# A two-layer diffusion backbone on 8 cores: two buffer sets exchanged, the tokens' reload moved, and squares of 13 norms added on VectorE

**Profiler page.** How to read it: one execution, slowest core, us unless ns; L and a number is a source line. 1 busy time by engine, 2 the same in 40 slices (tenths; PEclk the granted TensorE clock), 3 DMA queues, 4 the chain that set the end, 5 groups by cost and what they waited for, 6 DMA issues and landing times.

```text
span 1518.8 us, 22114 instructions; the slowest of 8 cores (1503.6 to 1518.8 us)
## 1 busy us (share of the span) xinstructions
PE 1457.6 (96%) x7197; PEld 683.8 (45%) x7197; DVE 894.4 (59%) x1304; ACT 644.1 (42%) x861; POOL 194.1 (13%) x353
## 2 busy tenths in 40 slices
PE   5987999999999899999999999999999999999997
PEld 4453545444444345344444444444444444444444
DVE  1687777756768646543329947629945435543446
ACT  2695887667777315450121126732035014201023
POOL 4201112112121210011101110011100000101000
PEclk9998999999999999999999999999999999999999
DMA  9996459457356894357455344341424436964303
GB/s 177 173 192 100 102 90 185 74 101 113 65 93 111 180 160 75 70 97 125 86 103 97 64 84 72 56 82 30 70 48 84 78 55 132 185 120 79 75 1 111
DMA packets 50063, 151.68 MB, mean 100 GB/s; under 512 B 5410, under 2 KB 11298, under 8 KB 49444
## 3 DMA queue, kind: packets, MB, share of 16 engines
q0 software_dynamic: 45184, 133.32, 50.8%
q1 hardware_dynamic: 4772, 16.96, 3.3%
HBM read 270.94 MB, written 8.42 MB: 184 GB/s over the span
## 4 chain that ended last, share of the span: by engine, by line
PE 84%; DMA 8%; issue 4%; ACT 2%; DVE 2%; POOL 0%; DVEq 0%; ACTq 0%; POOLq 0%
PE pb L864 37%; PE pb L879 18%; PE pb L729 5%; PE pb L799 4%; PE pb L779 4%; PE pb L615 3%; PE pb L547 2%; PE pb L682 2%; DMA ringF<-ffn_u 2%; DMA ringM<-lru_w_out 2%; PE pb L582 2%; PE pb L634 2%; PE pb L835 1%; DMA ringF<-modw 1%; PE pb L696 1%
## 5 line engine op out<-in xcount | busy, mean ns | idle before, releaser
L864 PE MATMUL pb<-h,ringF 128*128 128x512 bf16 x2624 | 585.0, 379 | 12.0 <-DMA ringF<-ffn_u 9.8
L864 PEld LDWEIGHTS pb<-h,ringF 128*128 128x128 bf16 x2624 | 254.4, 98 | 322.4 <-issue 21.1
L879 PE MATMUL pb<-FS,ringF 128*128 128x512 bf16 x1312 | 294.3, 381 | 0.0
L987 ACT ACTIVATE tff<-pb 128x512 f32<-128x512 f32 x176 | 104.8, 595 | 434.1 <-PE pb L864 427.5
L1393 DVE SCALAR_TENSOR_TENSOR tff<-tff,pb 128x512 f32<-128x512 f32 x176 | 120.6, 685 | 196.9 <-ACT tff L987 196.5
L1404 DVE SCALAR_TENSOR_TENSOR x_fm<-pb,modT,x_fm 128x512 f32<-128x512 f32 x200 | 149.0, 749 | 111.9 <-PE pb L879 110.1
L879 PEld LDWEIGHTS pb<-FS,ringF 128*128 128x128 bf16 x1312 | 127.6, 98 | 153.4 <-issue 5.2
L1397 DVE TENSOR_TENSOR FS<-tff,pb 128x512 bf16<-128x512 f32 x176 | 120.6, 685 | 74.8 <-PE pb L864 72.8
L938 ACT ACTIVATE h<-x_fm 128x1024 bf16<-128x1024 f32 x76 | 77.0, 1048 | 120.1 <-DVE x_fm L1300 78.6
L1155 DVE SCALAR_TENSOR_TENSOR tmpn<-x_fm,amod,rstd 128x512 f32<-128x512 f32 x120 | 86.6, 746 | 31.3 <-ACT rstd L950 26.6
L964 ACT ACTIVATE h<-tmpn,modT 128x512 bf16<-128x512 f32 x120 | 83.3, 718 | 36.7 <-DVE tmpn L1155 36.5
(11 more groups left out here) (205 smaller groups left out, 1484.1 us busy)
## 6 DMA issues: line engine op xcount, KB each, us to landing
ringF<-ffn_g POOLq DMA_DIRECT2D x45, 512.0 KB, 6.1
ringF<-ffn_u POOLq DMA_DIRECT2D x45, 512.0 KB, 6.8
ringF<-ffn_d POOLq DMA_DIRECT2D x36, 512.0 KB, 7.2
ringF<-modw POOLq DMA_DIRECT2D x34, 512.0 KB, 8.4
x_fm<-xin SPq DMA_DIRECT2D x4, 2048.0 KB, 13.5
yout<-x_fm SPq DMA_DIRECT2D x12, 512.0 KB, 3.8
ringM<-lru_in POOLq DMA_DIRECT2D x20, 256.0 KB, 5.7
ringF<-ffn_d POOLq DMA_DIRECT2D x12, 384.0 KB, 5.9
```

Of the source, the lines that this page charges most:

```text
L864: mm = e.matmul(banks[b], lhsT=wv[:, kc, u.j % 2 * 128:(u.j % 2 + 1) * 128], rhs=h[:, kc, tsl(u.tt)], start=(kc == 0), stop=(kc == KC - 1))
L879: mm = e.matmul(banks[b], lhsT=wv[:, jj, u.m % 2 * 128:(u.m % 2 + 1) * 128], rhs=FS[:, jj, tsl(u.tt % 2)], start=(jj == 0), stop=(jj == u. ...
L987: e.activation(out=tff[:, 1 + u.n % 3, :], in_=banks[u.use % 4], func=AF.Tanh, scale=0.5).then_inc(S["f_tanh"], 1)
```

**Starting point.**

| what | value |
|---|---|
| time, median of 3 runs | 1523.35 us (1520.74 to 1548.87) |
| the profiled execution: its time, its span | 1520.41 us, 1518.8 us |
| spans of the eight cores | 1503.6 to 1518.8 us |
| TensorE busy | 1457.6 us (96%) |
| VectorE busy | 894.4 us (59%) |
| ScalarE busy | 644.1 us (42%) |
| GpSimd busy | 194.1 us (13%) |
| chain that ended last, by engine | TensorE 84%, DMA 8%, issue 4%, ScalarE 2%, VectorE 2% |

**Computes.**

```
def rmsnorm(x, g):
    y = xf * lax.rsqrt(jnp.mean(xf * xf, axis=-1, keepdims=True) + EPS)
    return (y * g.astype(jnp.float32)).astype(x.dtype)
...
for i in range(DEPTH):                     # 2 layers
    hp = rmsnorm(xp, norm_mix[i]) * (1.0 + mp[:, 1]) + mp[:, 0]     # prompt; the same for the sample
    # layer 0: rglru_mixer (projection, conv of width 4, gates, two scans, output projection)
    # layer 1: chunk_mlp_mixer (projection, layernorm, mixing of 128 positions, output projection)
    xp = xp + mp[:, 2] * op
    hp = rmsnorm(xp, norm_ffn[i]) * (1.0 + mp[:, 4]) + mp[:, 3]
    xp = xp + mp[:, 5] * swiglu(hp, ffn_w_gate[i], ffn_w_up[i], ffn_w_down[i])
y_prompt = rmsnorm(xp, final_norm)
y_sample = rmsnorm(xs, final_norm)
```

**Change tried.** Three things. The sample's block c uses set `5 - c % 2` where it used `4 + c % 2`, so the last block leaves the space of the tokens in `x_fm` free, but for the gate weights. The reload of the sample's tokens is issued by the sync engine's queue after block 6 (its last quarter after the gates of block 7), where GpSimd's queue did it after block 7. And for norms 6 to 18 VectorE adds the eight bf16 squares in an fp32 accumulator, in the buffer `rstd` of that norm, writes the sum as two bf16 parts (high and rest) to `h`, and TensorE does two ones matmuls in place of eight. The order strings of all four engines are new; TensorE's has 581 filler turns (577 before) and VectorE's 104 turns C of the new generator.

```diff
@@ before()
-    return (1, 7) if c == 0 else None if c == 1 else (2, c - 2)
+    return None if c == 0 else (1, 7) if c == 1 else (2, c - 2)
...
+SUMMED = 6
...
@@ PLAN: the strings of pe, act, dve and pool
...
@@ set_of()
-            return SETS[c % 4 if r == 0 else c % 3 if r == 1 else 4 + c % 2]
+            return SETS[c % 4 if r == 0 else c % 3 if r == 1 else 5 - c % 2]
@@ pe_stats()
-            e.wait_ge(S["n_sq"], 4 * k + 4)
-            for kc in range(KC):
-                mm = e.matmul(banks[b], lhsT=onesB[:], rhs=h[:, kc, tsl(tt)], start=(kc == 0), stop=(kc == KC - 1))
+            if k >= SUMMED:
+                e.wait_ge(S["n_sp"], k - SUMMED + 1)
+            else:
+                e.wait_ge(S["n_sq"], 4 * k + 4)
+            parts = 2 if k >= SUMMED else KC
+            for kc in range(parts):
+                mm = e.matmul(banks[b], lhsT=onesB[:], rhs=h[:, kc, tsl(tt)], start=(kc == 0), stop=(kc == parts - 1))
@@ act_mixer()
-                        if (r, c) == (2, 1):
+                        if (r, c) == (2, 0):
@@ new on VectorE, woven in as C
+        def dve_sums(e):
+
+            done = 0
+            for k in range(SUMMED, len(NORMS)):
+                tt, acc = NORMS[k][2], rstd[:, k % 2, :]
+                if NORMS[k - 2][0] < 2:
+                    e.wait_ge(S["n_tm"], n_t(k - 2, 7))
+                else:
+                    e.wait_ge(S["fin_ok"], 8 * (NORMS[k - 2][2] + 1))
+                for kc in range(1, KC):
+                    e.wait_ge(S["n_sq"], 4 * k + kc // 2 + 1)
+                    if kc > 1:
+                        e.wait_ge(S["n_ac"], done)
+                    e.tensor_tensor(out=acc, in0=h[:, 0, tsl(tt)] if kc == 1 else acc, in1=h[:, kc, tsl(tt)], op=ALU.add).then_inc(S["n_ac"], 1)
+                    done += 1
+                    yield
+                e.wait_ge(S["n_ac"], done)
+                e.tensor_copy(out=h[:, 0, tsl(tt)], in_=acc).then_inc(S["n_ac"], 1)
+                done += 1
+                e.wait_ge(S["n_ac"], done)
+                e.tensor_tensor(out=h[:, 1, tsl(tt)], in0=acc, in1=h[:, 0, tsl(tt)], op=ALU.subtract).then_inc(S["n_sp"], 1)
+                yield
@@ dve_front(), xevict()
-                        e.wait_ge(S["pads"], 5)
+                        e.wait_ge(S["pads"], 4 + c)
@@ pool_late()
-            for i in range(8):
-                tt, q = 2 + i // 4, i % 4
-                e.dma_start(out=x_fm[:, tt, 2 * q:2 * q + 2, :], in_=d_xin[tt][:, 2 * q:2 * q + 2, :]).then_inc(S["xq%d" % i], 16)
-                yield
@@ sync_all()
+            e.wait_ge(S["ms_ok"], n_c(2, 6))
+            for q in range(4):
+                for tt in (2, 3):
+                    if (tt, q) == (3, 3):
+                        e.wait_ge(S["yg_mm"], g_last(2, 7))
+                    e.dma_start(out=x_fm[:, tt, 2 * q:2 * q + 2, :], in_=d_xin[tt][:, 2 * q:2 * q + 2, :]).then_inc(S["xq%d" % (4 * tt - 8 + q)], 16)
             e.wait_ge(S["ms_ok"], 24)
```

More of the change, by code:

```diff
@@ L329 @@
     "pe": """
[L330 to L337, removed]
@@ L338 @@
-        F M F2 M3 F M F2 M2 F M F M F M F M F6 M3 F2 M15 F M F11 M F81 M F15 M F112 M F28
+        D Z28 D Z45 D Z22 D Z2 P Z6 D Z22 D Z22 D Z22 D Z8 D Z13 P7 M P M P3 M3 P M P M3 P M4 P7 M2 P M3 P M2 Z3 M3 D Z17 D Z38 D Z6 M Z2 M Z3 M Z3 M Z3 M Z3
+        M Z3 M Z2 M3 D Z25 D Z23 D Z14 M Z18 D Z5 M Z5 P M3 D Z9 D F D F M D F M F D P7 D P M P M P D P M P D M P M3 P M2 P M2 P M F6 P F2 M Z2 M Z4 M Z3 M
+        Z5 F Z6 M2 Z13 P Z8 M Z3 F Z3 M Z3 F Z3 P M2 P F5 P F2 P F2 P M2 F M2 Z9 M Z3 M Z2 F2 D F M2 Z4 F M2 Z2 F2 D F Z6 F M2 Z9 M Z3 M Z3 M Z3 M F3 D Z10 M
@@ new lines @@
+        Z2 D M Z18 F2 P Z8 F2 Z5 F7 Z27 P Z26 F8 P8 Z5 F P8 M2 P F4 Z5 F P F4 P F P F P M2 F P M2 F P M2 F P M2 F M2 F5 M F P M2 F M2 F P M2 F P M2 P M F3 P
+        F P M2 F P M2 F P M2 F M2 D F M2 F3 P F M2 F P M2 F M2 F P M2 F P M2 F2 D F3 M2 F P M2 F M2 F P M2 Z6 M P M F P D F3 P M2 F M2 F P M2 F P M2 F P M2 F
+        P D F3 P M F M2 F M2 F M2 F M3 F D F3 D F M2 F M2 F M2 F M2 D F5 D F D F3 M6 F12 M10 F3 M F18 M3 F2 M2 F2 D F24 M F2 D F6 M2 F2 D F6 M3 F2 D F9 D M2
+        F2 D F3 D F5 D F D F5 D F5 M3 F2 D F6 M3 F2 D F6 M8 D F M3 F M F2 M2 F M F M F M F M2 F M D F2 M3 D F M F2 M2 D M F M F2 M F M2 F M D F D M F M F6 M3
@@ L339 @@
+        F2 M15 F3 M F15 M F32 M F16 M2 F7 M5 F M14 F M2 F M F M F M F M2 F M F2 M2 F M F M F M F M2 F M F2 M3 F M F2 M2 F M F M F M F M F5 M3 F2 M15 F3 M F14
+        M F75 M F18 M F105 M F26
     """,
     "act": """
-        S N7 M53 N M N3 M5 N M N M N M N M N M5 N M2 N M2 N2 M N2 M4 N M8 N M5 N M2 N M2 N M2 N6 M2 F M11 F M F M6 F M7 F M5 F2 M4 F M3 N2 M N2 M3 N M2 N2 M
-        N2 M N2 M N22 M N2 M N4 F V F V M2 F M2 V M2 F V M6 F M3 F M F M3 F M2 V M2 V M13 V M2 F V M6 F M3 F M2 F M2 V M2 F V M9 F M F M4 V M2 F V M7 F M3 F
@@ L343 @@
-        M F M4 F M5 V M F M V M2 V M F V M2 F M4 F M26 F3 N F N F4 N F N F N F N2 F N23 F5 N7 F N2 F N3 F N F N M N3 F N3 F N2 F2 M3 F3 M2 F5 M3 F4 M3 F4 M3
-        F3 M15 F2 M2 F4 N5 F N2 F N2 F N3 F N4 F N F N14 F N2 F N2 F N3 F N4 F N F N M N F N3 F N3 F N M18 F M F M2 F2 M2 F M F M F M6 N4 F N F N2 F N3 F N4
-        F N3 F N F N2 F N2 F N3 F N F18 N6 F N F N2 F N F35 N4 F N F5 N12
+        S N7 M55 N3 M N M3 N M N2 M2 N2 M N2 M N M N M24 N M N2 M4 N M2 N M N M N M N M N M N M N M N M N M6 F2 M2 F M2 F M10 F M4 F2 M4 F M4 N4 M3 N M2 N2 M
@@ new lines @@
+        N2 M N2 M N22 M N2 M N4 F V F V M2 F M2 V M2 F V M6 F M3 F M F M3 F M4 V M4 V M7 V M2 V M7 F M4 F M F M4 F M2 V M5 V F M4 F M F M2 F M4 F M5 V M3 V M
+        F M F M4 F M2 V M5 V F M3 V M F M2 V F M2 F M27 F N F6 N3 F2 N F N2 F N3 F N15 F N2 F N3 F3 N8 F N2 F N3 F2 N M N F N3 F N3 F N F M3 F3 M2 F5 M3 F4
+        M3 F4 M8 F M F M F M10 F3 N4 F2 N F N2 F N3 F N4 F N3 F3 N13 F N F2 N2 F N3 F N4 F N3 F3 N M F N3 F N3 F N2 F M18 F M F M2 F M10 F4 N4 F N F N2 F N2
+        F N3 F N4 F N F2 N F N2 F N2 F N3 F N F12 N4 F N2 F N F N2 F5 N F30 N4 F2 N F4 N12
@@ L346 @@
     """,
     "dve": """
-        S N8 D2 N6 P7 M P3 M P5 M P M3 P M3 P M2 P M3 P4 M P M17 D M2 D M2 N2 M N4 M D2 N2 M4 P M5 P M P F3 P2 F2 P2 F P M F P2 M F P2 M P M2 N2 M N M N M N2
-        M N2 M2 P M2 F P M F P4 M4 F M3 F M2 F M2 F M F P F P2 F2 P2 M4 F M3 F M2 F M D M F D M F4 N2 F N2 F2 N2 F M N2 M3 F M3 F M3 N2 F N2 F N2 F N2 F5 P
-        N2 P N4 P N2 P F3 P F P F P F2 P M2 F3 M3 F M P M F M P F5 P M2 F3 M F M P M F M P M F M F2 P M2 F3 M2 P M F M P M F M F3 P M2 F M3 P M P M F M F4 P
@@ L351 @@
[L351 to L354, removed]
@@ L355 @@
-        F M2 F M2 F M2 F M4 F M3 F M2 F M2 F M2 F M F M F M F2 M4 F M F M15 F2 N2 F N F N F N F N2 F N F5 N2 F N F2 N F N2 F N F N F70 N5 F N F2 N F2 N F N3
-        F N F2 N F N F N F N F106 N3 F N F2 N F N F N F N F15 N F N F2 N F2 N13
+        S N8 D2 N6 P7 M P3 M P5 M P3 M P2 M10 P3 M P M20 D M N D N M N6 M D P3 M D P2 M P M P M P M P M P M P M5 F4 P F M F M2 F M F M3 P M2 P M N2 M N P N P
+        N M N2 P N P3 M P M2 F M F2 M F2 M2 F M2 F M F M2 P3 F2 M4 F M F2 M F M F M F D M2 D M2 F3 N2 F N2 F N F N F M F N2 M9 N2 F N2 F N2 F N2 F5 P N2 P N4
@@ new lines @@
+        P N2 P F3 P F P F P F2 P M F M F2 M2 F M F2 M F P F M F M P F M2 F P F2 M P M F P M F M F M P F M3 F2 M2 F P F2 M F M P M F M F M2 P F2 M2 F M F2 M
+        F2 P F M2 F P M2 F M2 P F M F2 P F M F P M F M3 P F2 M3 F M F2 P F2 M F2 M3 F2 M F2 M F M F M F2 M2 F M F M F3 D M F D M F M2 F M2 F M4 C M2 F12 M2
+        C2 M4 C2 M4 C3 F4 N2 F N F N F N F N2 F N F2 C F C F C F C F C F C F C F C F3 M2 F N F N2 M N2 M F N F N F N F2 C F2 C3 F C F C2 F C F2 N6 F N2 F2 C
+        F2 C3 F C F C2 F C N F N2 F N F N2 F N F N F24 D F D F26 M8 F M6 F M2 F M3 F M F M5 F M2 F M2 F M5 F M3 F M F M6 F M2 F M2 F M5 F M3 F M F M2 F M5 F
@@ new lines @@
+        M D M F D M2 F M2 F M2 F M2 F M F M F2 M5 F2 M3 C M4 C2 M4 C2 M4 C3 F4 N2 F N F N F N F N2 F N F C F2 C3 F C F C F C F C F4 N F N F N F N F N F N F N
+        F2 N F2 C F C F C F C F C4 F2 N2 F3 N F N F N F N2 F N F C F2 C3 F C F C F C F C F2 N2 F N F N2 F N F N2 F4 M9 F M F M5 F M2 F M3 F M4 F M3 F M F M2
+        F M4 F M4 F M2 F M4 F M3 F M2 F M5 F M2 F M2 F M2 F M4 F M3 F M2 F M4 F M F M F M F M F M3 F M F M3 C M4 C2 M4 C2 M4 C2 F C F2 N2 F N F2 N F N2 F N F
+        N F2 C3 F C F C F C F C2 F2 N2 F N F2 N F N2 F N F N F46 C F4 C F C F3 C F C F3 C3 F2 N5 F N F2 N F2 N F C2 F C F C2 F C F C2 F4 N4 F N F N F N F N
@@ L357 @@
+        F91 C F2 C F C F C F C2 F C F C F2 N3 F N F2 N F N F N F N F13 N F N F2 N F2 N13
     """,
     "pool": """
-        S4 R8 L8 W6 K3 R6 K6 W R8 W2 R2 W9 R3 W R6 K4 R2 W2 R5 W8 K R2 K W2 R2 W R4 K W3 R4 K W3 R3 K W3 K R3 W3 R3 W4 R3 W R8 X8 W X5 W X W R2 W3 R2 W2 R15
-        W2 R5 W R9 W R3 W2 R3 W2 K R3 K R2 K2 R2 K R2 K R2 K2 R2 W8 R12 W8 K3 R2 K2 R2 K R K R K R2 W5 R24 X2 R2 X2 R2 X R2 X R6 X R2 X R2 X R2 X
+        S4 R8 L8 W6 K3 R6 K6 W R8 W2 R2 W10 R9 K4 R3 W2 R4 W8 K R2 K W2 R2 W R4 W2 K W R3 K R W3 R3 W2 K W R3 W3 K R3 W4 R3 W R8 X6 W3 R2 W5 R17 W2 R5 W R9 W
@@ L361 @@
```

(5 more changed lines are left out.)

**Predicted.** The prediction took TensorE to bound the kernel nearly everywhere. Its sum was 1523 - 16.9 (ones matmuls) - 3 (reload) + 2 (late evictions) = 1505 us, range 1495 to 1515.

**After the run.** Run time went down by 1.2%.

The changed kernel takes 1504.03 us (median of 4 runs, 1502.00 to 1505.06) against 1523.09 us before: a ratio of 0.9878, 95% interval 0.9865 to 0.9890, or 19 us less. A later series of both kernels gave 1502.68 against 1519.73 us, ratio 0.9890 (0.9869 to 0.9912).

What follows compares the result with a forecast made beforehand.

Steps and rivals of the forecast that it cites:

- 78 matmuls less on TensorE: Norms 6 to 18: six of eight ones matmuls leave TensorE in each of 13 norms, 16.9 us less.
- VectorE's added work: Adds, copy and subtraction in 13 norms: mostly beside FFN matmuls, charged 2 us for evictions that come late.
- The mean load of VectorE: From 860 to 1180 us: five norms raise VectorE's busy time from 202.31 to about 233 us, still below TensorE.
- VectorE's rate: In the norms' sums: 0.69 us per VectorE operation on 512 columns, nine operations or 6.2 us a norm.
- The earlier reload: At the output projection after the last LRU block: reload one block sooner by the other queue, about 3 us back.
- an earlier start of the sample: First sample block, freed from the second prompt round's end by exchanged sets: counted as nothing, fillers and weight transfers fill it.

**Why the sum came out right and three of its terms did not.**

The kernel became 19 us faster (1523.09 to 1504.03 us, ratio 0.9878), and 1505 us with a range of 1495 to 1515 was forecast. The main cause is the one that carried the forecast: 78 of 152 ones matmuls are gone from TensorE, the engine that is busy for 96% of the span before and after. The other steps were missed by 3 to 9 us each, and that these errors cancelled was luck.

- **78 matmuls less on TensorE: forecast 16.9 us, measured 17 to 19 us.** A kernel in which VectorE added the squares just the same and TensorE still ran eight matmuls a norm took 1521.45 us, as long as the kernel before (ratio 1.0001). Where an engine has no slack, work taken from its stream comes off at the rate of its instructions, 0.216 us for 512 columns.
- **VectorE's added work: forecast 2 us, as FFN evictions that come late; measured 5 us, give or take 2.** It is the difference between that kernel (ratio 1.0001) and the one with no sums on VectorE (1515.74 us, ratio 0.9967). The term was too small and in the wrong place: the adds cost TensorE 1.2 us in waits for evictions and 1.3 us ahead of the output projection, but 4.7 us at one norm, that of token tile 1 ahead of layer 1's mixer, where TensorE came to the ones matmuls before the chain of seven adds, copy and subtraction, with FFN operations of VectorE in between, had ended. On the mean of the eight cores the stretch around that norm took 7.9 us without and 13.4 us with VectorE's sums, and elsewhere the two kernels drift apart by 1 us at most: the other twelve norms cost next to nothing. The mean load of VectorE (64%; 228 of 320 us busy from 860 to 1180 us, where 233 were forecast) says nothing of that one place. In the changed kernel, putting that norm alone back on TensorE shortened the stretch by 2.5 us, but the kernel's median fell by only 1.0 us (1501.67 against 1502.68), within the spread of the runs. Whether the adds, placed earlier in VectorE's order, would have ended in time was not run. VectorE's rate was as expected: an fp32 add on 512 columns took 0.686 us, the copy to bf16 0.43 us. The Trainium skill (VectorE: DVE Perf Modes, "Mode 2×_2P — use both read ports for one tensor") says why: a copy can use both read ports on one tensor, an fp32 `tensor_tensor` cannot; the two durations agree.
- **The earlier reload: forecast 3 us less, because the projection no longer stops for its tokens.** The step looked only at the wait that goes, not at what the 4 MB meet. With the exchanged sets and the early reload alone, in the old order, the kernel took 1524.87 us, 3 to 4 us more: the reload is issued just ahead of the FFN weights, and TensorE waited 7.4 us for weights, where it had waited 6.5 us for weights and tokens before. How much of this the exchanged sets do is open, as none of the kernels had them alone. In the changed kernel the same wait is there (4.0 + 2.2 us), and FFN weights landed a median 11.2 us (gate) and 15.8 us (up) after issue between 480 and 560 us, against 6.9 and 10.0 us before (three transfers each). The sync engine's queue did not keep them apart. The Trainium skill (DMA: Bandwidth & Descriptors, "Issuing engines are not separate DMA queues") has it that transfers of all issuing engines run on the same 16 DMA engines and interleave; the trace agrees.
- **What the reload is worth depends on the order.** Put back to its old queue and place in the changed kernel it cost 5.5 to 7.3 us (1509.83 us): the new order runs 48 projection matmuls in a row behind the last block, and these stopped for 6.17 us and lost the full clock.
- **The new order strings: no term in the forecast; measured 8 to 9 us less.** Two kernels that differ in them alone took 1524.87 and 1515.74 us. Before, TensorE stood still three times for 2.1 to 3.4 us between 127 and 144 us and its granted clock averaged 0.86 from 100 to 150 us; in the changed kernel it is 1.00. Of the two kernels that differ in the order alone, the one with the new order reaches the second norm of the sample 7 to 8 us earlier (means of four cores: 280.6 against 288.7, and 274.4 against 281.8 us). The forecast counted nothing for an earlier start of the sample because filler matmuls and weight transfers fill the time. It said so of the exchanged sets, which no run isolated; the rows at 127 to 144 us show that ahead of the sample there was idle time that nothing filled, and the new order used it.

Together, from the kernel before by way of those with sets and reload alone, then with the new order too, then with VectorE's adds too, to the changed one: + 3 (sets and reload in the old order) - 8 (order) + 5 (adds) - 17 to 19 (matmuls) is - 17 to - 19 us. Each kernel is compared with the one before it, so this sum must come out; it is no separate proof. The waits for FFN weights are no term of their own in it: on the core with the longer span of each neighbouring pair they are 9 to 12 us before and 20 to 25 us after, 13 to 16 us with the reload put back, and 11 to 16 us with exchanged sets and early reload in the old order. So they have grown by the reload and the new order together.

**What to carry to other kernels.**

Work taken from an engine that is busy all the time counts in full, but the engine that takes it over needs its result early: look for the one consumer that sits too close behind (here one norm of 13), not at the mean load. A transfer that is started sooner must be charged for the transfers that it then overtakes or joins, and its worth measured in the order of work it will run in. A diff that rewrites an instruction order has made a change of its own, and the stretches where the bounding engine idles, or its clock sags, are where to look for what that is worth.

**What the runs showed of the hardware that was not expected.**

A wait of TensorE can cost more than its own length. After 2.95 us of idle ahead of the ones matmuls at 646 us, the granted clock was 0.50, 1.2 GHz instead of 2.4, and the next eight matmuls took 3.62 us instead of 1.89; without the wait it stayed at 1.00. The same after 4.03 us at 502 us: 0.56 granted, eight matmuls in 3.25 us. So these two waits cost some 1.7 and 1.4 us more. It does not follow every wait: in the same execution as the first, after 3.19 us of idle at 510 us the granted clock was 1.00. The Trainium skill (TensorE: Matmul & The Clock Gate, "Part 1: The HAM clock gate") says that the throttled clock is the default state and activity releases it; the two stops above agree with that.

With all eight cores at work on dense matmuls the mean granted clock of every core was 0.989 to 0.993 in the profiled execution of the changed kernel.

The spans of neighbouring cores differ, although each has the same program and the same amount of data. Of the cores 0 and 1, 2 and 3, 4 and 5, 6 and 7, one took 4.5 to 14.6 us longer than the other in every one of the 71 executions on record (1503.7 against 1495.8 us, 1502.9 against 1496.2, 1502.8 against 1492.9 and 1501.3 against 1495.6 us in the profiled one of the changed kernel), at granted clocks within 0.01 of each other, and which of the two it is changes from run to run. In all eight traces the core with the longer span of each pair was also the one whose TensorE waited longer for FFN weights (8.8 to 12.2 against 3.4 to 6.7 us in the kernel before). What makes one of a pair the slower is not shown. The metric follows the slower ones, so a difference of a few us between two traces of single cores is not yet one of the kernels.
